# Differential attention on eight cores: raw x in the scores, one pass over it, fp32 query transform

## The edit

- The first pass over x_T (16 loads of 512 KB) and the squares and sums made from it are gone. The norms come from row loads of x (`x_rows`, 8 loads of 1 MB) squared on ScalarE in units 0 and 1 (kind "x").
- The scores take x times gain. The first four `hT` tiles are made from raw x, their sums are multiplied by rstd in the score buffer on GpSimd in units 2 and 3, and the ALiBi bias is added on GpSimd in units 4 and 5; later `hT` tiles take x times rstd as before. The shift is left out of the scores.
- `q_tilde` is one fp32 matmul of 128 columns for a head (before: 256 and 128 columns in fp32r, with `wk` and `qT` split in high and low parts). `wk` has 4 slots and is not split.
- The gate third of `ada_w` is read and dotted in units 4 to 11 (kind "b", two in a unit) with the first `c_row`.
- `wv_raw` has 6 slots (before 5), and the loads run 5 ahead (before 3). The exponential for lambda moves to the start.

```diff
-            elif kind == "w" and u + 2 < UNITS:
-                yield kind, 2 * (u + 2) + i
+            elif kind == "x" and X_UNIT * u + i < NKT:
+                yield kind, X_UNIT * u + i
+            elif kind in "dr" and u == RSTD_UNIT:
+                yield kind, i
+            elif kind == "b" and u in GATE_DOTS:
+                yield kind, 2 * (u - GATE_DOTS[0]) + i
...
             for k in range(KT):
+                if k == KT - 1:
+                    load_last_wq()
...
                 if k < KT - 1:
                     load_wq(k)
-                if k < KT // 2:
-                    load_xT(2 * k)
-                    load_xT(2 * k + 1)
...
+            load_xT(0)
             load_wk(0)
+            load_xT(1)
             load_wk(1)
-            load_xT(KT)
-            load_xT(KT + 1)
             for e in range(3):
                 load_wg(e)
...
             load_wk(2)
             load_wk(3)
+            load_xr(0)
+            load_xr(1)
+            sp.dma_start(alibi[:], alibi_in).then_inc(alibi_loaded, 16)
...
+                    if kind == "x" and n + 2 < NKT:
+                        load_xr(n + 2)
+                    if kind == "b" and n + 2 < KT:
+                        load_ada_g(n + 2)
...
+            load_wv(3)
+            load_wv(4)
             load_wv(2)
...
-                load_wv(d + 3)
-                if d + 2 < KT:
-                    sp.wait_ge(gate_dotted, d + 1)
-                    sp.dma_start(ada_g[d % 2][:], ada_T[2, d + 2]).then_inc(ada_g_loaded[d % 2], 16)
+                load_wv(d + RAW_SLOTS)
...
# ScalarE
+            def square_xr(i):
+                act.wait_ge(xr_loaded[i % 2], 16 * (i // 2 + 1))
+                nc.scalar.activation(xr[i % 2][:], xr[i % 2][:], ACT.Square, accum_out=key_ssq[:, i:i + 1]).then_inc(key_ssq_ready, 1)
...
-                nc.scalar.activation(hT[k % 4][0][:], xT[k % 2][:], ACT.Copy).then_inc(h_hi_ready, 1)
+                nc.scalar.activation(hT[k % 4][0][:], xT[k % 2][:], ACT.Copy, scale=gain[:, k:k + 1]).then_inc(h_hi_ready, 1)
...
-            act.wait_ge(c2_loaded, 16)
-            nc.scalar.activation(c_row2[:], c_row2[:], ACT.Silu).then_inc(c_act2_ready, 1)
# VectorE
-                nc.vector.tensor_tensor(rest, qt_ps_view(n, 0), qt_view(n, 0).bitcast(F32), ALU.subtract).then_inc(qt_rest_ready, 1)
-                dve.wait_ge(qt_rest_ready, n + 1)
-                nc.vector.tensor_tensor(qt_view(n, 1), qt_ps_view(n, 1), rest, ALU.add).then_inc(qt_lo_ready, 1)
+                low(qt_view(n, 1), qt_ps_view(n), qt_view(n, 0), qt_lo_ready)
...
-                    nc.vector.tensor_tensor(tile, ps, bias, ALU.add).then_inc(sc_taken, 1)
+                    nc.vector.tensor_copy(tile, ps).then_inc(sc_taken, 1)
...
             for k in range(KT):
                 dot_ada(2 * k, 1, k)
-                if k >= 1:
-                    split_hq_lo(k - 1)
-                    split_wq_lo(k - 1)
+                if k < KT - 1:
+                    split_wq_lo(k)
+                else:
+                    for c in range(CH):
+                        split_last_wq_lo(c)
                 dot_ada(2 * k + 1, 0, k)
...
+                split_hq_lo(k)
...
+            def gate_dot(d):
+                dve.wait_ge(ada_g_loaded[d % 2], 16 * (d // 2 + 1))
+                nc.vector.scalar_tensor_tensor(out=ada_g[d % 2][:], in0=ada_g[d % 2][:], scalar=1.0, in1=c_row[:], op0=ALU.mult, op1=ALU.mult,
+                                               accum_out=mod_dot[:, 2, d:d + 1]).then_inc(gate_dotted, 1)
# GpSimd
-            for i in range(1, KT):
-                pool.wait_ge(sq_ready, i + 1)
-                if i >= 2:
-                    pool.wait_ge(sq_added, i - 1)
-                nc.gpsimd.tensor_tensor(sq_sum[:], sq_sum[:], sq[i % 2][:], ALU.add).then_inc(sq_added, 1)
...
+            def norm_scores(i):
...
+                pool.wait_ge(sc_taken, i + 1)
+                nc.gpsimd.tensor_tensor(tile, tile, rstd_row[:, 0:width], ALU.mult).then_inc(sc_normed, 1)
+
+            def bias_scores(i):
...
+                pool.wait_ge(sc_taken, i + 1)
+                nc.gpsimd.tensor_tensor(tile, tile, alibi[:, S - width:S], ALU.add).then_inc(sc_biased, 1)
# TensorE
-                    at0 = qt_bank(n) * BANK + 2 * P * i
-                    to = psB[:, at0:at0 + 2 * P]
-                    nc.tensor.matmul(to, wk[piece % 2][0][:, h, :], qT[:, b, :, :].rearrange("p v q -> p (v q)"), start=True, stop=False)
-                    last = nc.tensor.matmul(to[:, 0:P], wk[piece % 2][1][:, h, :], qT[:, b, 0, :], start=False, stop=True)
+                        pe.wait_ge(qT_by_act if b // 4 % 2 == 0 else qT_by_dve, b // 8 + 1)
+                    at0 = qt_bank(n) * BANK + P * i
+                    last = nc.tensor.matmul(psB[:, at0:at0 + P], wk[piece % WK_SLOTS][:, h, :], qT[:, b, :], start=True, stop=True)
```

More of the change, by code:

```diff
@@ L42 @@
 G_UNIT = 4
+WK_SLOTS = 4
+RAW_SLOTS = 5
+WIDEN = KT + RAW_SLOTS
 KB = 1024
 JB_ORDER = (7, 0, 6, 1, 5, 2, 4, 3)
-UNIT_WORK = (("s", 0), ("g", 0), ("q", 0), ("s", 1), ("s", 2), ("q", 1), ("g", 1), ("s", 3), ("w", 0), ("s", 4), ("q", 2), ("g", 2),
-             ("h", 0), ("s", 5), ("s", 6), ("l", 0), ("q", 3), ("g", 3), ("s", 7), ("w", 1))
+UNIT_WORK = (("s", 0), ("g", 0), ("x", 0), ("q", 0), ("s", 1), ("s", 2), ("x", 1), ("q", 1), ("b", 0), ("g", 1), ("x", 2), ("s", 3), ("s", 4), ("q", 2), ("g", 2),
+             ("x", 3), ("h", 0), ("d", 0), ("s", 5), ("b", 1), ("r", 0), ("s", 6), ("l", 0), ("q", 3), ("x", 4), ("g", 3), ("r", 1), ("s", 7))
+X_UNIT = 5
+RSTD_UNIT = 1
+NORM_GROUP = 1
+RAW_K = 2 * (NORM_GROUP + 1)
+GATE_DOTS = range(4, 12)
 LAST = ((0, 7), (0, 6), (0, 5), (0, 4), (1, 7), (0, 3), (1, 6), (0, 2), (1, 5), (0, 1), (1, 4), (0, 0), (1, 3), (1, 2), (1, 1), (1, 0))
@@ L162, in build_program @@
     xT = [at(f"xT{i}", 12 + 4 * i, [P, S]) for i in range(2)]
[L163 to L166, removed]
+    wk = [at(f"wk{i}", 20 + 4 * i, [P, H, P]) for i in range(WK_SLOTS)]
+    qT = at("qT", 44, [P, 2 * H, P])
     hq = [at(f"hq_{v}", 60 + 8 * j, [P, KT, P], F32R) for j, v in enumerate(("hi", "lo"))]
@@ L173, in build_program @@
     hT = [[at(f"hT_{v}{i}", 166 + 8 * i + 4 * j, [P, S], F32R) for j, v in enumerate(("hi", "lo"))] for i in range(4)]
-    sq = [at(f"x_sq{i}", 76 + 4 * i, [P, S]) for i in range(2)]
-    sq_sum = at("x_sq_sum", 84, [P, S])
-    diag = at("rstd_diag", 76, [P, NKT, P])
+    xr = [at("x_rows0", 36, [P, D]), at("x_rows1", 198, [P, D])]
+    diag = at("rstd_diag", 36, [P, NKT, P])
     own = at("x_own_n", 90, [P, D])
@@ L193, in build_program @@
     tT = [[at(f"tT_{v}{i}", 98 + 8 * i + 4 * j, [P, H, P], F32R) for j, v in enumerate(("hi", "lo"))] for i in range(2)]
-    c_row2 = at("c_row2", 76, [P, D])
-    ada_g = [at("ada_gate0", 198, [P, D]), at("ada_gate1", 122, [P, D])]
+    ada_g = [at("ada_gate0", 36, [P, D]), at("ada_gate1", 198, [P, D])]
     wv = [[at(f"wv_{v}{i}", 134 + 16 * i + 8 * j, [P, D], F32R) for j, v in enumerate(("hi", "lo"))] for i in range(2)]
-    wv_raw = [at(f"wv_raw{i}", 166 + 8 * i, [P, D]) for i in range(5)]
+    wv_raw = [at(f"wv_raw{i}", kb, [P, D]) for i, kb in enumerate((166, 174, 182, 198, 76, 190))]
     tT_full = [at(f"tT_full{i}", 190 + 4 * i, [P, H, P]) for i in range(2)]
@@ L229, in build_program @@
     wq_last_loaded = [sem(f"wq_last_loaded{c}") for c in range(CH)]
-    wk_loaded = [sem(f"wk_loaded{i}") for i in range(2)]
+    wk_loaded = [sem(f"wk_loaded{i}") for i in range(WK_SLOTS)]
     wg_loaded = [sem(f"wg_loaded{i}") for i in range(3)]
     xc_loaded = [sem(f"xc_loaded{i}") for i in range(2)]
-    wv_loaded = [sem(f"wv_loaded{i}") for i in range(5)]
-    c2_loaded = sem("c2_loaded")
+    wv_loaded = [sem(f"wv_loaded{i}") for i in range(RAW_SLOTS + 1)]
+    xr_loaded = [sem(f"xr_loaded{i}") for i in range(2)]
     ada_g_loaded = [sem(f"ada_g_loaded{i}") for i in range(2)]
@@ L301, in raw_slot @@
     def raw_slot(i):
-        slots = [e % 3 for e in range(KT)] + [(1, 2, 0, 3, 4)[e % 5] for e in range(KT)]
+        slots = [e % RAW_SLOTS for e in range(WIDEN)] + [RAW_SLOTS]
+        while len(slots) <= i:
+            slots.append(slots[len(slots) - RAW_SLOTS - 1])
         return slots[i], slots[:i].count(slots[i])
@@ L323, in _, with load_xT, load_xr, load_ada_g @@
         def _(sp):
[L324 to L332, removed]
+            def load_xT(k):
+                if k >= 2:
+                    sp.wait_ge(h_lo_ready, k - 1)
+                sp.dma_start(xT[k % 2][:], x_T[k]).then_inc(xT_loaded[k % 2], 16)
+            def load_xr(i):
+                if i >= 2:
+                    sp.wait_ge(key_ssq_ready, i - 1)
+                elif i == 1:
+                    sp.wait_ge(hq_full_ready, KT)
+                sp.dma_start(xr[i % 2][:], x_rows[i]).then_inc(xr_loaded[i % 2], 16)
+            def load_ada_g(d):
+                if d < 2:
+                    sp.wait_ge(key_ssq_ready, NKT)
+                    sp.wait_ge(rstd_ps, 2)
+                else:
```

(143 more changed lines are left out.)

169 lines of the change are left out of this document (66 added, 103 removed).

## The program it belongs to

```python
mod = silu(c) @ ada_w + ada_b                    # [1, 3 * 2048]
shift, scale, gate = jnp.split(mod[:, None, :], 3, axis=-1)
h = rmsnorm(x, norm_g) * (1.0 + scale) + shift   # x: [1024, 2048]
q, k, v, g = split(h @ w_in)                     # 8 heads, two maps each, q and k 128 wide, v 256 wide
s = q @ k.T - slopes * dist                      # causal
p = softmax(s)
o = (p[map 0] - lam * p[map 1]) @ v
o = rmsnorm(o, subln_g) * (1.0 - lam_init) * silu(g)
out = rmsnorm(x + gate * (o @ w_out), final_g)
```

## Where the time went without the edit

| what | value |
|---|---|
| the profiled execution: span of its slowest core | 758.9 us |
| the median time of the runs, beside it | 764.85 us |
| busy: TensorE, VectorE, ScalarE, GpSimd | 624.8, 582.9, 363.3, 229.3 us |
| moved by DMA | 166.22 MB, mean 219 GB/s |
| first slices of the span (19 us each), DMA busy | 9 tenths or more, 10 slices long |
| chain: loads of `ada` and of x_T | 11% and 7% of the span |
| chain: score matmuls L1087, `q_tilde` L1071 and L1072 | 23%, 5% and 2% |
| chain at 225.6 to 231.9 us (unit 0) | `wk_hi`, the exponential for lambda with its table load, `neg_lam`, `shift_lam` |
| chain at 536.0 to 547.4 us | `x_cols_hi`, `wv_hi`, a table load, `c_row`, `ada_gate`, `tT_lo`, then the first matmuls with w_v |

### One profiled run, no edit

One profiled execution on the slowest core, in us unless ns is written; L12 is line 12 of the kernel. 1 busy time (PEld: TensorE's weight loads), 2 busy tenths in 40 slices (PEclk: granted clock), 3 DMA queues, 4 the chain that ended last, 5 costly groups with the idle time before them and its releaser, 6 DMA issues.

```text
span 758.9 us, 8896 instructions; the slowest of 8 cores (751.7 to 758.9 us)
## 1 busy us (share of the span) xinstructions
PE 624.8 (82%) x3320; PEld 540.1 (71%) x3320; DVE 582.9 (77%) x656; ACT 363.3 (48%) x440; POOL 229.3 (30%) x110
## 2 busy tenths in 40 slices
PE   4434345556899999999999999998899999998983
PEld 2222234434688998999899989887799999996762
DVE  2586758878888778877887887679699777787864
ACT  3524242233644444444444444465755555548652
POOL 0325240000933443444333334314123322243002
PEclk9966566776899999999999999999999999999996
DMA  8999999999553433444444444461599888847792
GB/s 256 350 341 336 326 342 346 345 316 338 167 160 121 138 114 125 132 137 139 139 133 133 138 139 139 139 206 71 194 311 303 254 295 270 301 158 241 255 345 69
DMA packets 36907, 166.22 MB, mean 219 GB/s; under 512 B 4225, under 2 KB 4481, under 8 KB 24193
## 3 DMA queue, kind: packets, MB, share of 16 engines
q1 hardware_dynamic: 36866, 165.67, 67.5%
HBM read 164.60 MB, written 1.05 MB: 218 GB/s over the span
## 4 chain that ended last, share of the span: by engine, by line
PE 59%; DMA 23%; DVE 11%; ACT 5%; issue 2%; POOL 0%; ACTq 0%; SPq 0%; POOLq 0%; DVEq 0%
PE psA L1087 23%; PE psA L1121 13%; DMA ada<-ada_T 11%; DMA xT<-x_T 7%; PE psB L1230 6%; PE psB L1097 6%; PE psB L1071 5%; DMA wv_raw<-w_vo 3%; PE psB L1072 2%; DVE ada L810 2%; DVE wg_lo L718 2%; PE psA L1250 1%; DMA wg_raw<-w_g 1%; PE psA L1131 1%; DVE wo_lo L718 1%
## 5 line engine op out<-in xcount | busy, mean ns | idle before, releaser
L977 POOL TENSOR_TENSOR wk_lo<-wk_raw,wk_hi 128x1024 fp32r<-128x1024 f32 x30 | 77.1, 2571 | 172.1 <-ACT wk_hi L461 172.1
L810 DVE SCALAR_TENSOR_TENSOR ada<-ada,c_row 128x2048 f32<-128x2048 f32 x32 | 85.5, 2672 | 54.2 <-DMA ada<-ada_T 54.2
L1087 PE MATMUL psA<-hT_hi,q_tilde_hi 128*128 128x512 f32 (+5 forms) x384 | 112.8, 348 | 4.7 <-DVE scores L760 3.8
L1087 PE MATMUL psA<-hT_lo,q_tilde_hi 128*128 128x512 f32 (+5 forms) x384 | 111.0, 343 | 0.0
L1087 PE MATMUL psA<-hT_hi,q_tilde_lo 128*128 128x512 f32 (+5 forms) x384 | 110.9, 343 | 0.0
L1146 PE MATMUL psA<-wq_hi,hq_hi 128*128 128x512 f32 x60 | 29.9, 648 | 89.1 <-DVE wq_lo L718 89.1
L763 DVE TENSOR_TENSOR scores<-psA,scores 128x1024 f32<-128x1024 f32 (+3 forms) x96 | 71.3, 753 | 27.0 <-PE psA L1087 27.0
L465 ACT ACTIVATE q_tilde_hi<-psB 128x512 fp32r<-128x512 f32 x64 | 38.3, 599 | 104.2 <-PE psB L1072 104.1
L1146 PEld LDWEIGHTS psA<-wq_hi,hq_hi 128*128 128x128 f32 x60 | 16.7, 308 | 99.4 <-DVE wq_lo L718 86.7
L1087 PEld LDWEIGHTS psA<-hT_hi,q_tilde_hi 128*128 128x128 f32 x384 | 69.3, 191 | 11.7 <-DVE scores L760 4.1
L1087 PEld LDWEIGHTS psA<-hT_lo,q_tilde_hi 128*128 128x128 f32 x384 | 71.2, 190 | 6.3
(11 more groups left out here) (155 smaller groups left out, 1465.1 us busy)
## 6 DMA issues: line engine op xcount, KB each, us to landing
ada<-ada_T SPq DMA_DIRECT2D x32, 1024.0 KB, 15.6
wv_raw<-w_vo SPq DMA_DIRECT2D x32, 1024.0 KB, 7.1
xT<-x_T SPq DMA_DIRECT2D x32, 512.0 KB, 10.4
wk_raw<-w_k SPq DMA_DIRECT2D x32, 512.0 KB, 4.2
wg_raw<-w_g SPq DMA_DIRECT2D x64, 256.0 KB, 2.7
ada_gate<-ada_T SPq DMA_DIRECT2D x16, 1024.0 KB, 7.3
wq_raw<-w_q SPq DMA_DIRECT2D x15, 1024.0 KB, 19.0
x_cols_raw<-x_cols SPq DMA_DIRECT2D x16, 512.0 KB, 8.1
```

The source lines that it names most:

```text
L810: nc.vector.scalar_tensor_tensor(out=ada[n % 4][:], in0=ada[n % 4][:], scalar=1.0, in1=c_row[:], op0=ALU.mult, op1=ALU.mult, accum_out=mod ...
L977: nc.gpsimd.tensor_tensor(wk[n % 2][1][:], wk_raw[n % 2][:], wk[n % 2][0][:].bitcast(F32), ALU.subtract).then_inc(wk_lo_ready, 1)
L1087: last = nc.tensor.matmul(psA[:, to:to + c1 - c0], qt[m][a][:, kk, jb * P:(jb + 1) * P], hT[(2 * g + kk) % 4][b][:, c0:c1], start=(kk == 0 ...
```

## Measured

The changed kernel takes 773.86 us (median, 771.21 to 774.51) against 765.31 us before: the ratio is 1.01, with a 95% interval of 1.0079 to 1.0122. It is slower, where 698 us had been forecast. One run of a kernel further down (754.7 us), in which two cores of one die showed a granted clock of 0.88 and 0.89, is left out of that kernel's range.

What follows compares the result with a forecast made beforehand. DMA bounds the kernel up to 178 us, TensorE the score units, w_out loads the end; 25 + 14 + 6 + 18 - 3 + 4 + 8 = 72 us off gives 693, shaded to 698 us, range 682 to 722.

Steps and rivals of the forecast that it cites:

- VectorE, 16 us busy in a unit of 19.6, loses 2.7 us and gets two dots: Score units: VectorE drops 2.7 us of q_tilde work, takes two dots of 2.3 to 2.7 us in units 4 to 11.
- units 0 and 1 read 8 MB of rows more and give back 3 us: First two score units: 8 MB of extra row reads cost 3 us of the gain.
- 5 us of shading: Whole kernel: the summed 693 us was raised to 698 us for in-order stalls.
- the lambda exponential: Score unit 0: the exponential stops holding TensorE, 6 us gained.
- Sixteen fp32 products would give 1.7 us a unit; I count 1.2.: Score units, query transform: one fp32 matmul a head replaces two fp32r passes; 1.2 us over 15 units, 18 us gained.
- First stage 25 us, way into the scores 14 us.: Before the scores: 8.39 MB fewer loads at 334 GB/s save 25 us; work leaving the 31 us way saves about 14.
- 4 us before the product with w_v, 8 us at w_out.: Behind the scores: second silu and its table leave, 4 us; of at most 10.85 us waiting for w_out, 8 go.
- The rival named, fp32 matmuls that show both their weight loads and take 0.6 us a head: Score units: 4.3 us more in each of 16, 69 us, ending near 780 us; slower by over 0.2% got 0.03.

## Afterwards

### Why the prediction failed

The forecast was 698 us, 72 us less than before in the sum of its terms; measured were 773.86 us, 1% more than before. The direction was wrong. (Units are the 16 steps of the score stage; the stretches below are read from the slowest core of each profile, where 758.9 us became 772.3, a loss of 13.4 us.)

**Main cause, shown by a run.** Loads of x rows and of the gate third of `ada_w` were put into SyncE's program at the place where VectorE or ScalarE frees their buffers. SyncE, which issues every load in program order, then stands there until the other engine has come to the same place, and loses the lead over it that kept three small `wg` tiles coming. A unit with gate dots takes 23.4 us in the mean against 19.7 before; in one of them the DMA engines are busy 0.53 of the time and TensorE waits for a 256 KB tile. With these loads issued one or two places later, and nothing else changed, such units take 20.0 us in the mean and the kernel 741.17 us, 4% less than the changed kernel and 2.7% less than the one before. Two further runs show what lengthens the stall: with the loads at their early place but the dots and squares cut to 64 columns the kernel took 741.47 us, and with their loads cut too 726.36 us.

**The step that failed: "VectorE, 16 us busy in a unit of 19.6, loses 2.7 us and gets two dots", and "units 0 and 1 read 8 MB of rows more and give back 3 us".** The forecast asked if the engines and the DMA had room for the moved work, and they had: VectorE is busy 16.3 us in such a unit, and with the later issue 239 GB/s passed with TensorE full. It did not ask when the issuing engine could issue; 5 us of shading was all that it kept for in-order stalls. Units 4 to 11 lost 30.1 us where 10 us of gain were counted, and units 0 to 3 lost 16.2 us where 8 us were (6 for the lambda exponential and 1.2 in each unit, less 3). That is 64 of the 85 us between the forecast's 72 us of gain and the trace's 13.4 us of loss.

**"Sixteen fp32 products would give 1.7 us a unit; I count 1.2."** Mis-sized: 0.3 us a unit was measured. The price of the new form was right: a head takes 0.20 us as fp32, where 0.22 was counted. The price of the old one was not: a 256-column and a 128-column fp32r pass were put at 0.33 us a head, from the mean lengths of their records (332 and 225 ns), which overlap. From start to start the two hold TensorE for 0.22 us a head, the 128-column pass alone for 0.06. Sixteen heads take 3.56 us before and 3.23 us as fp32, and an undisturbed unit gains 0.4 us in all (19.2 against 19.6). "Perfetto Trace Analysis", a page of the Trainium skill, says in its section "Tensor Engine Instruction (MATMUL, LD_WEIGHTS)" that the end of a TensorE record is an estimate and not observed; the starts 0.06 us apart under records of 0.22 us agree.

**"First stage 25 us, way into the scores 14 us."** Together 39 us forecast, 24.7 measured. The last modulation dot ends at 185.2 us before and 169.0 after, 16.2 us for the 25. The forecast took the dot at 178.4 us for the last, but that was the one before it. The last dot before the change, then the one after, on VectorE's timeline:

```profile
182.98 2.29 DVE L810 SCALAR_TENSOR_TENSOR ada<-ada,c_row 128x2048 f32<-128x2048 f32 x1
```

```profile
166.74 2.28 DVE L809 SCALAR_TENSOR_TENSOR ada<-ada,c_row 128x2048 f32<-128x2048 f32 x1
```

Up to the last dot 54.1 MB move instead of 61.0: 7.0 MB less and not 8.4, because loads of the next stage are now issued ahead of the end. The DMA engines are busy 0.98 of the stage both times, at 320 GB/s in the mean after and 329 before. Part of that difference lies in the first 12 us, where 141 GB/s move on the profiled core after and 217 before; two small loads (`lam_rows` and `subln_row`) now stand there, but no run moved them back. VectorE's order of dots and splits was tried: with both dots of a step ahead of the split the last column of the gain, which the scores need, came 0.8 us earlier (166.4 us against 167.2, medians of eight cores), and the kernel stayed at 740 to 744 us. From the last dot to the first score tile 23.8 us became 15.9, a gain of 7.9 for the 14.

**"4 us before the product with w_v, 8 us at w_out."** From unit 12 to the end of the last product with w_v 3.7 us came in, of the 7.6 counted for it (4 for the silu and 3.6 for three units); units 12 and 13 gave 0.5 of them. Behind it 4.5 us came in for the 8. The waiting for w_out loads did go as forecast: ScalarE waits 5.0 us for them in place of 13.5, and TensorE's product with w_out takes 42.4 us (715.0 to 757.4) in place of 52.0 (695.6 to 747.6). But it begins 7.1 us behind the last product with w_v and not 5.6, and what follows it takes 14.9 us against 11.3. In the trace after, ScalarE takes the squares of the attention output only at 707.9 us, behind two splits of weight tiles, when the last product with w_v ends; before it took them at 688.1 us, 1.9 us ahead of that end. And all four blocks of the output are taken by VectorE behind the end of the product with w_out, where before two of the four were done ahead of it. No run tested either.

**The rival named, fp32 matmuls that show both their weight loads and take 0.6 us a head,** did not happen: a head takes 0.20 us. That the kernel came out near the 780 us of that rival is chance.

**Still open.** Of the 16.2 us that units 0 to 3 lose, issuing the loads later gave back 5.5 (2.5 of 12.8 in the medians of the eight cores). Moving the spreading of the key norms from unit 1 into unit 2 only moved the stall (28.5 to 17.7 us for one step, 19.1 to 26.6 for the next) and left the kernel at 740 to 744 us. With the early issue kept, cutting the squares to 64 columns gave back 5.1 us and cutting the row loads as well 7.0 more; what each is worth with the later issue was not run.

### What to carry to other kernels

Where one engine issues all loads in order, put a load in its program behind the place where its buffer comes free, not at it. Here one place later was enough: 773.86 us became 741.17. At the place itself all loads behind it were late, with bandwidth to spare. Before moving work into a stage with room, read how far ahead the issuing engine runs there and what its smallest ring of buffers covers. Price a pipelined matmul by the distance between starts, not by the mean length of its records.

### What the runs showed of the hardware

Near the end of the products with w_v GpSimd's two 2048-wide products, which were apart before (665.34 and 682.27 us), run back to back in the kernel after, and VectorE's subtractions beside them get long. It costs TensorE little: its one wait there is 1.9 us, against 2.7 us before. GpSimd's timeline, then VectorE's (start, us):

```profile
677.22 6.66 POOL L1026 TENSOR_TENSOR gate_n<-gate_n,subln_row 128x2048 f32<-128x2048 f32 x1
683.83 4.60 POOL L1029 TENSOR_TENSOR gate_diag<-ident,gate_cols 128x2048 f32<-128x2048 f32 x1
```

```profile
673.13 1.22 DVE L719 TENSOR_TENSOR tT_lo<-tT_full,tT_hi 128x1024 fp32r<-128x1024 f32 x1 [1.71 <-ACT tT_hi L673]
675.73 3.68 DVE L719 TENSOR_TENSOR wv_lo<-wv_raw,wv_hi 128x2048 fp32r<-128x2048 f32 x1 [1.38 <-ACT wv_hi L546]
679.33 5.62 DVE L719 TENSOR_TENSOR x_cols_lo<-x_cols_raw,x_cols_hi 128x1024 fp32r<-128x1024 f32 x1
684.88 4.63 DVE L719 TENSOR_TENSOR tT_lo<-tT_full,tT_hi 128x1024 fp32r<-128x1024 f32 x1
```

VectorE's subtraction of two 128x1024 tiles takes 1.22 us alone and 5.62 and 4.63 us beside them, and each of the two ends 1.1 us, about its own length alone, behind the end of GpSimd's instruction: 684.95 us behind 683.88, and 689.51 behind 688.43 (GpSimd's spans are rough). The Trainium skill, "SBUF — State Buffer", section "SBUF: two separate sides", describes the port pair of the two engines as an exclusive lock that a VectorE instruction with two SBUF inputs and a GpSimd instruction that reads SBUF take for their whole length; the trace agrees, by these numbers. No run moved GpSimd's work to test it.

The DMA engines reached 442 GB/s in a slice of 0.58 us of a burst, while in stretches of 30 to 60 us of the full first stage 329 to 345 GB/s move before the change.
